# Two reads of a gather's index moved in VectorE's order of work, in the expert stage of a transformer kernel

## The chip, the cores and the metric

The kernel runs on one core of one Trainium2 chip. The metric is the device time of one execution in microseconds (us). The kernel has five instruction queues: TensorE (PE), VectorE (DVE), ScalarE (ACT), GpSimd (POOL) and SyncE (SP), which here only issues DMA transfers. Each runs its instructions in the order written, and they wait for each other by semaphores.

## The reference

512 tokens of width 1024 go through two blocks. The first is pooling and latent attention with a mixture of experts behind it; the second is a gated delta rule beside sparse attention. The change lies in the experts, which compute:

```python
logits = ht @ w_router + b_router               # 32 experts, the best 4 for each token
gates = softmax(top_vals)
def expert_block(xblk, e):                      # rows of the tokens that chose e
    gu = xblk @ w_gate_up[e] + b_gate_up[e]     # 1024 x 2048
    gate = minimum(gu[:, :1024], 7.0)
    up = clip(gu[:, 1024:], -7.0, 7.0)
    act = gate * sigmoid(1.702 * gate) * (up + 1)
    return act @ w_down[e] + b_down[e]          # 1024 x 1024
y = y.at[row_tok].add(row_gate * yb)
```

## The kernel before

Each expert has 12 MB of weights: eight loads of 1 MB for gate and up (c = 0 to 7, one block of 128 input rows each) and four for down (c = 8 to 11). The loads go, one after the other, through six raw slots (c % 6), and a slot's next load is issued once it has been read.

The experts are ordered so that "big" ones (up to 128 tokens) and "small" ones (up to 64) alternate. A turn of the loop (`Fori(0, PAIRS - 1)`, 14 turns, on every engine) does one small and one big expert, and a fifteenth turn is written out behind it. There are two kinds of arithmetic.

- For a **small** expert TensorE multiplies the raw f32 chunks (`gate_up_small` L1795, `down_small` L1833). TensorE itself frees the raw slot (`raw_used`).
- For a **big** expert each f32 chunk is split in two: ScalarE makes a rounded part, hi (L1579), VectorE makes the remainder, lo (L2023), each 128 x 2048, and TensorE multiplies hi and lo (`gate_up` L1767, `first_gate_ups` L1783, `down` L1823). VectorE's lo frees the raw slot (`lo_ready`). There are six buffers each for hi and lo.

In a turn j the parts s = 0 to 11 are split, called hi(s) and lo(s) here: s = 0 to 3 are the down chunks of the big expert of the turn before (its loads 8 to 11), and s = 4 to 11 are the gate and up chunks of this turn's big expert (its loads 0 to 7). TensorE's order in a turn is:

1. `small_turn`: gate and up of the small expert (raw), in it `list_next` behind chunk 4; turn the big expert's rows; wait for `index_ready`; `down` of the earlier big expert with parts 0 to 3, each when its lo is ready.
2. `big_gate_ups`: `first_gate_ups` with parts 4 and 5, then parts 6 and 7, the biases, part 8, `list_next`, parts 9, 10 and 11.
3. turn the next small expert's rows (L1743); wait for `index_ready`; `down_small` of this turn's small expert.

**The index.** Each expert's token rows are gathered from DRAM by GpSimd. VectorE marks the rows (`list_of`), TensorE sums the marks to row numbers (`list_rows`, L1729, in column 0 of PSUM bank 6), VectorE reads that column into the index (`index` L2042 for a big expert, `index_small` L2047 for a small one), and GpSimd gathers by it, once the rows before have been turned on TensorE (`rows_turned`). The down products write bank 6, so TensorE waits for `index_ready` ahead of them.

SyncE's order in a turn: loads 6 and 7 of the big expert and 8 to 11 of the small one, each when one of lo(4) to lo(9) is done; load 0 of the next small expert after lo(10), the store of the big expert's rows (512 KB), load 1 after lo(11); loads 2 to 5 when `down_small` has used its four chunks; loads 6 to 11 when the small expert's gate and up have used theirs; then loads 0 and 1 of the next big expert in the same way, and its loads 2 to 5 after lo(0) to lo(3).

```python
def index(at):
    dve.wait_ge(sig("rows_loaded"), 16 * at)
    dve.wait_ge(sig("index_done"), at)
```

Of the kernel before, what the change touches and what calls it, by code (L numbers as in the profile page):

```python
# [1356 lines left out]
def experts(nc, a, m):  # L1357
# [26 lines left out]
    def first(j):  # L1384

        return CHUNKS * j + CHUNKS
# [12 lines left out]
    def expert_at(eng, at):  # L1399

        return eng.value_load(f["order"][0:1, bass.ds(at, 1)], min_val=0, max_val=E - 2)
# [5 lines left out]
    def flat(ap, h):  # L1407
        return ap[:, 4 * h:4 * h + 4, :].rearrange("p k n -> p (k n)")

    with nc.Block() as block:  # L1410
# [602 lines left out]
        def _(dve):  # L2013
# [7 lines left out]
            def make_lo(n, part, slot, counts=1):  # L2021
                dve.wait_ge(sig("hi_ready"), n + 1)
                V.tensor_tensor(lo[part], raw_slot(m, slot), hi[part].bitcast(F32), ALU.subtract).then_inc(sig("lo_ready"), counts)  # L2023

            def lo_of_pair(j, s):

                make_lo(first(j) + s, s % PARTS, (s + 8 if s < 4 else s - 4) % SLOTS)
# [5 lines left out]
            def list_of(columns, e):  # L2033

                for t in range(T):
                    ins = V.tensor_scalar(hot[:, t, :], columns, m["slot"][:, t, bass.ds(e, 1)], None, ALU.is_equal)
                ins.then_inc(sig("hot_ready"), 1)
# [4 lines that stand above are left out]
                V.tensor_copy(f["index"], bank[6][:, 0:1]).then_inc(sig("index_ready"), 1)  # L2042

            def index_small(at):
                dve.wait_ge(sig("rows_loaded"), 16 * at)
                dve.wait_ge(sig("index_done"), at)
                V.scalar_tensor_tensor(out=f["index"], in0=bank[6][:, 0:1], scalar=2.0, in1=f["half"], op0=ALU.mult, op1=ALU.add).then_inc(sig("index_ready"), 1)  # L2047

            def clip(n):

                wait_used(dve, n)
                for h in range(2):
                    V.tensor_scalar(up[:, h, :], bank[2 + h][:], LIMIT + 1.0, 1.0 - LIMIT, ALU.min, ALU.max).then_inc(sig(f"clipped{h}"), 1)  # L2053

            def gated(b):

                for h in range(2):
                    dve.wait_ge(sig(f"clipped{h}"), b + 1)
                    dve.wait_ge(sig("sigm_ready"), 2 * b + h + 1)
                    V.scalar_tensor_tensor(out=up[:, h, :], in0=sigm[:, h, :], scalar=SIGM_MAX, in1=up[:, h, :], op0=ALU.min, op1=ALU.mult).then_inc(sig("gated"), 1)  # L2060

            def times_gate(b):

                for h in range(2):
                    dve.wait_ge(sig("gated"), 2 * b + h + 1)
                    V.scalar_tensor_tensor(out=act_[:, h, :], in0=bank[h][:], scalar=LIMIT, in1=up[:, h, :], op0=ALU.min, op1=ALU.mult).then_inc(sig(f"act_ready{h}"), 1)

            def clip_small(j):

                wait_raw(dve, j, 7)  # L2070
                V.tensor_scalar(up[:, 0, :], bank[2][:], LIMIT + 1.0, 1.0 - LIMIT, ALU.min, ALU.max).then_inc(sig("clipped_small"), 1)

            def gated_small(j):

                dve.wait_ge(sig("clipped_small"), j + 1)
                dve.wait_ge(sig("sigm_small"), j + 1)
                V.scalar_tensor_tensor(out=up[:, 0, :], in0=sigm[:, 0, :], scalar=SIGM_MAX, in1=up[:, 0, :], op0=ALU.min, op1=ALU.mult).then_inc(sig("gated_small"), 1)

            def times_gate_small(j):

                dve.wait_ge(sig("gated_small"), j + 1)
                V.scalar_tensor_tensor(out=act_[:, 0, :], in0=bank[0][:], scalar=LIMIT, in1=up[:, 0, :], op0=ALU.min, op1=ALU.mult).then_inc(sig("act_small"), 1)

            def rows_lo(n):

                for h in range(2):
                    dve.wait_ge(sig("xT_hi"), 2 * n - 1 + h)
                    V.tensor_tensor(flat(xT_lo, h), bank[5 - h][:], flat(xT_hi, h).bitcast(F32), ALU.subtract).then_inc(sig("xT_lo"), 1)

            def act_lo(h, n):  # L2090
                dve.wait_ge(sig(f"actT_hi{h}"), n)
                V.tensor_tensor(flat(actT_lo, h), bank[4 + h][:], flat(actT_hi, h).bitcast(F32), ALU.subtract).then_inc(sig(f"actT_lo{h}"), 1)  # L2092

            def small_turn(j, last=False):

                at = 2 * j + 3
                if last:
                    list_of(iota, E - 1)
                else:
                    list_of(iota_small, expert_at(dve, at))  # L2100
                act_lo(0, j + 1)
                act_lo(1, j + 1)
                if last:
                    index(at)
                else:
                    index_small(at)
                for s in (0, 1, 2, 3):
                    lo_of_pair(j, s)
                clip_small(j)
                lo_of_pair(j, 4)  # L2110
                gated_small(j)
                rows_lo(j + 2)
                lo_of_pair(j, 5)
                times_gate_small(j)
# [14 lines left out]
            with dve.Fori(0, PAIRS - 1) as j:  # L2129
                small_turn(j)  # L2130
                list_of(iota, expert_at(dve, 2 * j + 4))
                for s in (6, 7, 8, 9, 10):
                    lo_of_pair(j, s)
                index(2 * j + 4)
                lo_of_pair(j, 11)
                clip(first(j) + 11)
                gated(j + 1)
                times_gate(j + 1)

            j = PAIRS - 1  # L2140
            small_turn(j, last=True)
            for s in range(6, CHUNKS):
                lo_of_pair(j, s)
# [1602 lines left out]
```

## Time and profile before

| | |
|---|---|
| median of 3 runs | 1780.13 us (1775.78 to 1780.58) |
| the profiled execution | 1780.13 us, its span 1778.5 us |
| granted TensorE clock, mean | 0.955 of full |
| TensorE busy | 1611.2 us, 91% |
| VectorE busy | 1068.7 us, 60% |
| ScalarE busy | 781.4 us, 44% |
| GpSimd busy | 265.9 us, 15% |
| DMA, mean over the span | 279 GB/s |

The span is what the profiler saw of the execution, from first to last instruction. A matmul's end is modelled, so a busy TensorE is not one at its peak. The expert stage lies between about 270 and 1370 us of the span, and a turn of its loop takes 66 to 69 us in it.

### The profile page before, as it was taken

How to read it: one execution, taken by the hardware profiler on the slowest of the kernel's cores; microseconds unless marked ns; L12 is line 12 of the kernel's file. 1: busy time of each engine (PE TensorE's matmuls, PEld its weight loads, DVE VectorE, ACT ScalarE, POOL GpSimd, SP SyncE). 2: the span in 40 equal slices, each digit the busy share in tenths (PEclk: the TensorE clock that was granted, in tenths of full speed). 3: DMA queues.
4: the chain of work that ended last, by engine and by line, in shares of the span. 5: the costliest groups of instructions: out<-in, count | busy, mean ns of one | idle time of the engine just before them, and what ended most of it. 6: DMA issues, size and time to landing. Idle time of an engine off the chain costs nothing. (4 is left out here: it accounts for less than half of the span.)

```text
span 1778.5 us, 22633 instructions
## 1 busy us (share of the span) xinstructions
PE 1611.2 (91%) x7599; PEld 1089.3 (61%) x7600; DVE 1068.7 (60%) x1418; ACT 781.4 (44%) x996; POOL 265.9 (15%) x348
## 2 busy tenths in 40 slices
PE   6998987999899899899899899899899899998998
PEld 3555455646646656656655645556565468878996
DVE  5466755635635645645645645645588567987663
ACT  5443312533533533533533533534563654436541
POOL 0140321010010010010010010010064000005420
PEclk9997968999999999999999999999999899999999
DMA  6031836999999999999999999999998412201001
GB/s 219 8 117 65 338 139 225 412 393 389 421 395 392 420 393 395 421 396 398 408 394 398 414 393 379 404 394 381 417 387 294 147 62 93 95 25 72 1 25 48
DMA packets 107661, 496.42 MB, mean 279 GB/s; under 512 B 22817, under 2 KB 40846, under 8 KB 57330
## 3 DMA queue, kind: packets, MB, share of 16 engines
q1 hardware_dynamic: 97554, 474.02, 67.0%
q0 software_dynamic: 10048, 21.64, 3.7%
q8 instruction: 33, 0.54, 0.1%
q14 instruction: 26, 0.21, 0.0%
HBM read 476.60 MB, written 19.02 MB: 279 GB/s over the span
## 5 line engine op out<-in xcount | busy, mean ns | idle before, releaser
L2023 DVE TENSOR_TENSOR part<-ring,part 128x2048 fp32r<-128x2048 f32 x138 | 314.6, 2295 | 120.9 <-ACT part L1579 120.7
L1579 ACT ACTIVATE part<-ring 128x2048 fp32r<-128x2048 f32 x136 | 256.8, 1913 | 209.8 <-DMA ring<-in_w_down 174.1
L1823 PE MATMUL bank<-part,actT_hi 128*128 128x512 f32 x544 | 166.9, 433 | 56.1 <-DVE part L2023 55.8
L1767 PE MATMUL bank<-part,xT_hi 128*128 128x512 f32 x816 | 207.3, 396 | 0.0
L2023 DVE TENSOR_TENSOR part<-rest,part 128x2048 fp32r<-128x2048 f32 x64 | 146.0, 2303 | 66.3 <-ACT part L1579 66.3
L1767 PEld LDWEIGHTS bank<-part,xT_hi 128*128 128x128 f32 x816 | 149.7, 188 | 33.0 <-issue 3.9
L1823 PEld LDWEIGHTS bank<-part,actT_hi 128*128 128x128 f32 x544 | 114.5, 214 | 85.6 <-DVE part L2023 52.9
L1795 PE MATMUL bank<-ring,rest 128*64 128x512 f32 x720 | 163.7, 595 | 2.1 <-ACT rest L1599 1.4
L1579 ACT ACTIVATE part<-rest 128x2048 fp32r<-128x2048 f32 x64 | 120.8, 1912 | 21.6 <-DMA rest<-in_w_down 19.6
L1795 PEld LDWEIGHTS bank<-ring,rest 128*64 128x64 f32 x720 | 49.8, 137 | 99.1 <-issue 87.5
L2227 POOL DMA_INDIRECT rest<-h_rows,rest x17 | 17.3, 1019 | 619.2 <-PE bank L1743 582.5
L1767 PE MATMUL bank<-part,xT_lo 128*128 128x512 f32 x408 | 109.2, 390 | 0.0
L1783 PE MATMUL bank<-part,xT_hi 128*128 128x512 f32 x272 | 76.5, 428 | 33.9 <-DVE part L2023 33.1
L1823 PE MATMUL bank<-part,actT_lo 128*128 128x512 f32 x272 | 92.8, 426 | 0.0
L1783 PEld LDWEIGHTS bank<-part,xT_hi 128*128 128x128 f32 x272 | 54.8, 207 | 52.7 <-issue 41.4
L1767 PEld LDWEIGHTS bank<-part,xT_lo 128*128 128x128 f32 x408 | 76.6, 188 | 16.4
L2092 DVE TENSOR_TENSOR actT_lo<-bank,actT_hi 128x512 fp32r<-128x512 f32 x34 | 22.0, 685 | 107.2 <-ACT actT_hi L1604 107.2
L3047 PE MATMUL bank<-hT_hi,w_hi 128*128 128x512 f32 x216 | 85.8, 397 | 0.0
L3047 PE MATMUL bank<-hT_lo,w_hi 128*128 128x512 f32 x216 | 84.2, 390 | 0.0
L3047 PE MATMUL bank<-hT_hi,w_lo 128*128 128x512 f32 x216 | 84.1, 389 | 0.0
L1614 ACT ACTIVATE rest<-bank 128x512 f32<-128x512 f32 x34 | 18.4, 593 | 142.6 <-PE bank L1767 142.6
L2053 DVE TENSOR_SCALAR rest<-bank 128x512 f32<-128x512 f32 x34 | 21.9, 686 | 94.2 <-PE bank L1767 94.2
(554 smaller groups left out, 2817.6 us busy)
## 6 DMA issues: line engine op xcount, KB each, us to landing
ring<-in_w_gate_up SPq DMA_DIRECT2D x194, 1024.0 KB, 9.2
ring<-in_w_down SPq DMA_DIRECT2D x66, 1024.0 KB, 9.2
rest<-in_w_gate_up SPq DMA_DIRECT2D x62, 1024.0 KB, 9.6
rest<-in_w_down SPq DMA_DIRECT2D x62, 1024.0 KB, 9.7
ring<-in_w_in SPq DMA_DIRECT2D x14, 1024.0 KB, 5.1
rest<-in_w_ada SPq DMA_DIRECT2D x8, 1536.0 KB, 6.7
ring<-in_w_out SPq DMA_DIRECT2D x16, 512.0 KB, 6.0
expert_rows<-rest SPq DMA_DIRECT2D x16, 512.0 KB, 7.9
```

Source lines behind the costliest of these rows:

```text
L1579: nc.scalar.activation(hi[part], raw_slot(m, slot), ACT.Copy).then_inc(sig("hi_ready"), counts)
L1614: nc.scalar.activation(sigm[:, h, :], bank[h][:], ACT.Sigmoid, scale=ALPHA).then_inc(sig("sigm_ready"), 1)
L1767: ins = nc.tensor.matmul(bank[g][:], rows[:, c, :], w[:, g * 512:(g + 1) * 512], start=first, stop=last, skip_group_check=True)
L1783: nc.tensor.matmul(bank[g][:], xT_hi[:, c, :], w[:, g * 512:(g + 1) * 512], start=(c == 0 and w is w_hi[0]), stop=False, skip_group_check= ...
L1795: ins = nc.tensor.matmul(bank[2 * u][h * SMALL:(h + 1) * SMALL, :], xT_small[:, c, :], w[:, (2 * u + h) * 512:(2 * u + h + 1) * 512], star ...
L1823: ins = nc.tensor.matmul(bank[6 + g][:], rows[:, n, :], w[:, k, g * 512:(g + 1) * 512], start=first, stop=last, skip_group_check=True)
L2023: V.tensor_tensor(lo[part], raw_slot(m, slot), hi[part].bitcast(F32), ALU.subtract).then_inc(sig("lo_ready"), counts)
L2053: V.tensor_scalar(up[:, h, :], bank[2 + h][:], LIMIT + 1.0, 1.0 - LIMIT, ALU.min, ALU.max).then_inc(sig(f"clipped{h}"), 1)
L2092: V.tensor_tensor(flat(actT_lo, h), bank[4 + h][:], flat(actT_hi, h).bitcast(F32), ALU.subtract).then_inc(sig(f"actT_lo{h}"), 1)
L2227: return pool.indirect_dma_start(out=f["xg"], out_offset=None, in_=m["h2_dram"], in_offset=bass.IndirectOffsetOnAxis(ap=f["index"].bitcast ...
L3047: ins = M.matmul(bank[i % 2][:], w[:, k, o], h[k // 4][:, k % 4, :], start=(k == 0 and h is hT_hi and w is w_hi[n % 2]), stop=(k == KT - 1 ...
```

## The change

VectorE's order of work is changed in two places. In `small_turn` the index of the small expert is read behind lo(0) and lo(1) instead of ahead of them. In the loop the index of the big expert is read behind lo(8) instead of behind lo(10). In the fifteenth turn only the first of the two applies (there with the last expert's `index`). No other engine's program is touched.

```diff
--- before.py
+++ after.py
@@ -2100,11 +2100,13 @@
                     list_of(iota_small, expert_at(dve, at))
                 act_lo(0, j + 1)
                 act_lo(1, j + 1)
+                for s in (0, 1):
+                    lo_of_pair(j, s)
                 if last:
                     index(at)
                 else:
                     index_small(at)
-                for s in (0, 1, 2, 3):
+                for s in (2, 3):
                     lo_of_pair(j, s)
                 clip_small(j)
                 lo_of_pair(j, 4)
@@ -2129,10 +2131,11 @@
             with dve.Fori(0, PAIRS - 1) as j:
                 small_turn(j)
                 list_of(iota, expert_at(dve, 2 * j + 4))
-                for s in (6, 7, 8, 9, 10):
+                for s in (6, 7, 8):
                     lo_of_pair(j, s)
                 index(2 * j + 4)
-                lo_of_pair(j, 11)
+                for s in (9, 10, 11):
+                    lo_of_pair(j, s)
                 clip(first(j) + 11)
                 gated(j + 1)
                 times_gate(j + 1)
```

## Rows read from the trace of the kernel before

**Rows 1.** The page: TensorE's busy time, and GB/s in 40 slices of the span

```profile
PE 1611.2 (91%) x7599; PEld 1089.3 (61%) x7600; DVE 1068.7 (60%) x1418; ACT 781.4 (44%) x996; POOL 265.9 (15%) x348
...
GB/s 219 8 117 65 338 139 225 412 393 389 421 395 392 420 393 395 421 396 398 408 394 398 414 393 379 404 394 381 417 387 294 147 62 93 95 25 72 1 25 48
```

**Rows 2.** Waits, all of TensorE's: waiting <- waited for: us, times, longest

```profile
PE bank L1823 <- DVE part L2023: 55.8, 16, 3.9
PE bank L1783 <- DVE part L2023: 33.1, 16, 3.8
```

**Rows 3.** Timeline of VectorE: start us, us, engine, line, what [idle before <-releaser]

```profile
1002.06 2.28 DVE L2023 TENSOR_TENSOR part<-ring,part 128x2048 fp32r<-128x2048 f32 x1
...
1013.15 4.49 DVE L2023 TENSOR_TENSOR part<-rest,part 128x2048 fp32r<-128x2048 f32 x2 [3.03 <-ACT part L1579]
...
1019.77 0.15 DVE L2042 CAST rest<-bank 128x1 int32<-128x1 f32 x1
1019.84 2.28 DVE L2023 TENSOR_TENSOR part<-ring,part 128x2048 fp32r<-128x2048 f32 x1
...
1045.95 0.16 DVE L2047 SCALAR_TENSOR_TENSOR rest<-bank,rest 128x1 int32<-128x1 f32 x1 [4.60 <-PE bank L1729]
...
1053.66 2.29 DVE L2023 TENSOR_TENSOR part<-ring,part 128x2048 fp32r<-128x2048 f32 x1 [7.55 <-ACT part L1579]
1056.14 2.29 DVE L2023 TENSOR_TENSOR part<-ring,part 128x2048 fp32r<-128x2048 f32 x1 [0.19 <-ACT part L1579]
```

**Rows 4.** Timeline of TensorE in the same turn, columns as in rows 3

```profile
1019.28 0.25 PE L1729 MATMUL bank<-rest 128*128 128x1 f16 x4
1019.40 2.08 PE L1767 MATMUL bank<-part,xT_hi 128*128 128x512 f32 x8
...
1022.23 1.98 PE L1767 MATMUL bank<-part,xT_hi 128*128 128x512 f32 x8
...
1028.20 3.65 PE L1833 MATMUL bank<-ring,rest 128*64 128x512 f32 x16
...
1045.59 0.25 PE L1729 MATMUL bank<-rest 128*128 128x1 f16 x4
...
1056.01 1.19 PE L1823 MATMUL bank<-part,actT_hi 128*128 128x512 f32 x4 [3.84 <-DVE part L2023]
```

**Rows 5.** Timeline of ScalarE, ahead of lo(0)

```profile
1051.71 1.91 ACT L1579 ACTIVATE part<-ring 128x2048 fp32r<-128x2048 f32 x1 [11.20 <-DMA ring<-in_w_down]
```

**Rows 6.** Timeline of the DMA queue: issues; us spans the issues of a row

```profile
1015.61 2.53 SPq L1234 DMA_DIRECT2D rest<-in_w_down  x2
...
1020.01 0.34 SPq L1234 DMA_DIRECT2D ring<-in_w_gate_up  x1
...
1022.28 10.21 SPq L1234 DMA_DIRECT2D ring<-in_w_gate_up  x3
```

**Rows 7.** Windows: busy us by engine, TensorE clock, DMA share, GB/s

```profile
1030.00:1032.00 2.00, 2.00 (x12) 0.69 (x10) 1.92 (x5) 0.00 (x0) 2.00 (x5) 1.00 0.57 127
```

**Rows 8.** Timeline of TensorE: L1783 behind its waits, in six turns

```profile
338.30 2.10 PE L1783 MATMUL bank<-part,xT_hi 128*128 128x512 f32 x8 [2.02 <-DVE part L2023]
...
869.56 3.65 PE L1783 MATMUL bank<-part,xT_hi 128*128 128x512 f32 x8 [2.22 <-DVE part L2023]
...
1004.47 2.10 PE L1783 MATMUL bank<-part,xT_hi 128*128 128x512 f32 x8 [2.56 <-DVE part L2023]
...
1206.99 3.41 PE L1783 MATMUL bank<-part,xT_hi 128*128 128x512 f32 x8 [3.81 <-DVE part L2023]
...
1276.50 2.09 PE L1783 MATMUL bank<-part,xT_hi 128*128 128x512 f32 x8 [2.73 <-DVE part L2023]
...
1308.68 1.63 PE L1783 MATMUL bank<-part,xT_hi 128*128 128x512 f32 x6 [1.16 <-DVE part L2023]
```

**Rows 9.** Timeline of GpSimd: issues of the two gathers

```profile
1029.09 1.01 POOL L2227 DMA_INDIRECT rest<-h_rows,rest  x1 [39.86 <-PE bank L1743]
...
1052.97 1.02 POOL L1520 DMA_INDIRECT rest<-h_rows,rest  x1 [20.82 <-PE bank L1736]
```


## The prediction

> **What bounds the kernel now.** I read the page first: TensorE is busy for 91% of the span, and the transfers of the expert stage run at 379 to 421 GB/s for most of it [rows 1]. Two resources are thus nearly full, and the table of waits has to say who waits for whom. In it TensorE's two largest waits lie in the expert loop, and both are for VectorE's line 2023, the remainder (lo) of a weight chunk: 55.8 us in 16 waits ahead of the down products (L1823) and 33.1 us in 16 ahead of the first gate and up products (L1783) [rows 2]. One turn then has to be followed in the timelines, engine by engine; I take 1004 to 1072 us.
>
> In that turn VectorE makes lo(8) and lo(9) from 1013.15, then lo(10), reads the index at 1019.77 and makes lo(11) from 1019.84 to 1022.12. In the short half it reads the index at 1045.95 after 4.60 us of idling, and makes lo(0) only at 1053.66 and lo(1) at 1056.14 [rows 3]. TensorE lists rows at 1019.28, goes straight on at 1019.40, and starts the small expert's down at 1028.20; it lists again at 1045.59 and starts the big expert's down at 1056.01 after 3.84 us idle [rows 4]. ScalarE, ahead of lo(0), had waited 11.20 us for the transfer of w_down [rows 5]. Why does that transfer come then? The queue issues two loads from 1015.61, one at 1020.01 and three in the 10.21 us from 1022.28: the second and third of those three wait until small down products at 1028.20 have freed raw slots [rows 6]. Just there the DMA engines run dry: 57% busy, 127 GB/s, from 1030 to 1032 [rows 7]. So it is a ring: TensorE reaches the small down, that frees slots, loads 2 to 8 come in at full rate, ScalarE and VectorE split the last of them, and TensorE's down of the big expert follows. A TensorE delay between lo(0) and the small down goes right round this ring. A VectorE delay counts where TensorE catches up with it.
>
> **Part B, the index of the big expert, moved from behind lo(10) to behind lo(8).** Nothing is added or removed: one read of 0.15 us, which pushes the next instruction back by 0.07 us, is passed by two lo of 2.28 us. Its wait is what matters. It needs the list products, which TensorE issues behind the products on part 8, at 1019.28 [rows 4]. VectorE ends lo(8) at 1013.15 + 2.28 = 1015.43, so it now stands until 1019.28 + 0.36 = 1019.64 (0.36 is what passed between list and index in the short half, 1045.59 to 1045.95 [rows 3, 4]). Behind it in VectorE's order stand lo(9), lo(10) and lo(11). lo(9) runs 1019.71 to 1021.99, and TensorE can take it 0.13 us later (as 1002.06 + 2.28 to 1004.47 [rows 3, 8]), at 1022.12. Before, it went on at 1019.40. TensorE waits 2.72 us. Its next chunk takes 2.83 us (1019.40 to 1022.23 [rows 4]), longer than the 2.20 us between the starts of two lo (4.49 for two, 2.29 for one), so lo(10) and lo(11) are in time. The index is not gained by anyone: the gather that it feeds waits for the row turn on TensorE (L1743), and starts at 1029.09 [rows 9]. The loop has 14 turns: 14 x 2.72 = 38.1 us. Bounds: the list comes at the same place in every turn, so only 2.6 to 2.8 us a turn, 36 to 39 us, if it is on the ring; 0 if it is not.
>
> The three loads that wait for lo(9), lo(10) and lo(11) go out at about 1022.0, 1024.2 and 1026.4 instead of near 1018, 1020.0 and 1022.3 [rows 6]. With the store between them (0.5 MB) that is 3.7 MB, 8.7 us at 421 GB/s [rows 1]. Their data flow from about 1024 (a slot freed near 1030 ends the dry spell at 1032, so 2 us from slot to data), and are in near 1033. The slots that start the ring free near 1030 + 2.7 = 1033 and their data flow at 1035. It fits by 1 to 2 us; I put nothing on it, with up to 1 us a turn (14 us) as upper bound.
>
> **Part A, the index of the small expert, moved from ahead of lo(0) to behind lo(1).** The value is ready at 1045.95 and lo(0) starts 7.7 us later, so VectorE gains nothing. But TensorE waits for this index (index_ready) ahead of the down products, since they overwrite the bank in which it stands. It will be read at 1056.14 + 2.29 = 1058.43 less 0.07, done at 1058.51, and the down starts at 1058.64 instead of 1056.01: 2.63 us later. Behind it all of TensorE's order moves, but the next stop absorbs most. There TensorE waits for lo(5), whose time hangs on the transfers and not on TensorE. The 15 waits of the loop's turns and of the last turn sum to 33.1 - 1.16 (the sixteenth, at 1308.68, outside) = 31.9 us [rows 2, 8]; 15 x 2.63 = 39.5. Two of them are longer than 2.63, by 1.18 and 0.10 [rows 8], and give nothing back. So 39.5 - 31.9 + 1.3 = 8.9 us remain. Bounds: 0 (all absorbed) and 39.5 (none).
>
> What else waits: ScalarE's copy of y follows the down's end, so hi(6) and lo(6) come some 2.5 us later, and TensorE needs lo(6) only after both first chunks, about 7 us on: covered. The small gather moves from 1052.97 to about 1058.6 [rows 9]; its rows are turned after the big gate and up products, just ahead of the next small down (1028.20 in this turn [rows 4]), over 30 us later, and its bias loads, 5 us late, are used ahead of the products on part 8, some 20 us on. Nothing.
>
> **The clock.** When TensorE stands, it may come back at the lower of its two levels (1.2 instead of 2.4 GHz): after 2.22 us the eight products took 3.65 us, after 2.73 us 2.09 us [rows 8]. Of nine waits between 2.0 and 2.8 us at L1783 three came back slow. So the new 2.72 us wait of part B costs 14 x 1/3 x 1.55 = 7.2 us (0 to 21.7). The three slow restarts at L1783 with waits of 2.2 to 2.4 us vanish with their waits: -4.7. The wait before the big down grows from 3.8 to 6.5 us; its restart is slow already, in part (four products in 1.19 us [rows 4], 1.8 at the slow rate), so 0 to 0.9 us a turn, I take 0.4: 6.0. Together 8.5.
> The Trainium skill, TensorE: Matmul & The Clock Gate, section "HAM oscillation — how this bites in real kernels", tells of a kernel in which the clock falls in each of its waits and the slow restart is paid every time. By that rule the new wait would cost all of the 21.7 us; the restarts here are mixed, so it stands as a rival.
>
> **Sum.** 38.1 + 8.9 + 8.5 = 55.5 us. The profiled execution took 1780.13 us (span 1778.5), which is also the median of the three: 1835.6, so 1835 us, 3.1% slower.
>
> **The rivals.**
> 1. The clock falls at every new wait. For: four of fifteen did at L1783, all later than 860 us. Against: six of nine of like length did not. Time: 38.1 + 8.9 + 21.7 + 13.5 - 4.7 = 77.5, 1858 us.
> 2. The late loads collide: loads 0 and 1 still occupy the DMA engines when the slots of the small down come free, 1 us a turn. For: the margin is 1 to 2 us. Time: 1835 + 14 = 1849.
> 3. Part A is wholly absorbed and restarts cost nothing: TensorE's delay is part B alone, 1818 us. Against: the mean wait at L1783 is 33.1 / 16 = 2.07 us [rows 2], less than the 2.63.
> 4. The transfers and not TensorE set the turn, so its new waits only shorten the 3.8 us that it stands anyway. For: the DMA engines are nearly full. Against: they run dry at 1030 to 1032 [rows 7], and only TensorE can restart them. Time: 1780 us, no change; it decides if the dry spell were filled in the profile.
> 5. Faster: the early index_small wait, 4.60 us of idle VectorE, holds up lo(0), and moving it frees up to one lo of 2.28 us ahead of the big down: 15 x 2.28 = 34 us less, 1746 us. It decides only if the list came after hi(0), at 1051.71 + 1.91 = 1053.6; it comes 8 us before [rows 4, 5].
>
> **How the numbers follow.** My forecast 0.60, rival 1 0.14, rival 2 0.10, rival 3 0.08, rival 4 0.06, rival 5 0.02. Single runs of this kernel differ by up to 0.3%, so a change below about 0.3% can't be told from none. Slower: 0.92; no difference: 0.06; faster: 0.02. The range reaches down past the case without any clock cost (38.1 + 8.9 - 4.7, 1822) and rival 3, and up to rival 1: 1814 to 1858. It leaves out rivals 4 and 5 and some of the rest.
>
> **What the new profile would show.** Part B: a new wait of TensorE at L1767 for L2023, 14 times, 2.7 us, and idle of some 4 us at VectorE's L2042 for L1729. Part A: the wait at L1823 6 to 6.5 us instead of 3.8, released by L2047 or L2023, the one at L1783 near zero in most turns; no idle at L2047. The turn grows from 67 to near 71 us, the DMA engines' dry spell from 1.5 to 4 or 5 us. I would be wrong if the list products come before VectorE gets to the index (lo(8) late by itself), or if TensorE's waits grow and the turn does not.

## The result, and the profile after

The changed kernel took 1843.35 us (median of 4 runs, 1841.66 to 1846.11) against 1780.36 us: a ratio of 1.0364, interval 1.0344 to 1.0382, so 63 us slower. The forecast was 1835 us, in a range of 1814 to 1858. The profiled execution took 1843.58 us, its span 1841.9 us, 63.4 us more than before.

The page first. TensorE's busy time has hardly grown (1622.8 us for 1611.2), its share has fallen to 88%, and the transfers run more thinly than before [rows 1]: 332 to 422 GB/s in the slices of the expert stage, 15 of them below 370, where none stood below 379.

```profile
PE 1622.8 (88%) x7599; PEld 1098.3 (60%) x7600; DVE 1069.8 (58%) x1418; ACT 780.4 (42%) x996; POOL 286.3 (16%) x348
...
GB/s 211 40 82 124 318 86 332 340 416 347 364 411 351 365 391 348 412 366 343 414 359 356 422 354 369 402 358 360 411 377 291 223 88 69 92 46 69 1 24 46
```

TensorE's waits answer to [rows 2]. The wait ahead of the down products is now put down to the two index reads (L2047, and once L2042), and there is a new one at L1767 of 35.9 us in 14 times. That at L1783 is left outside the turns alone, and 5.5 us are new waits for loads at the small expert's gate and up products (L1795; it was 0.7 us before).

```profile
PE bank L1823 <- DVE rest L2047: 86.6, 14, 6.5
PE bank L1767 <- DVE part L2023: 35.9, 14, 2.6
...
PE bank L1823 <- DVE rest L2042: 6.3, 1, 6.3
...
PE bank L1795 <- DMA ring<-in_w_gate_up: 5.2, 10, 0.6
...
PE bank L1783 <- DVE part L2023: 1.4, 1, 1.4
...
PE bank L1795 <- DMA rest<-in_w_gate_up: 0.3, 1, 0.3
```

One turn on VectorE, as in [rows 3]: the small index is read behind lo(1), at 1037.88; the big one, behind lo(8) of 1059.78, after 4.20 us of standing. Behind it lo(9), then lo(10) and lo(11) in one row.

```profile
1033.19 2.29 DVE L2023 TENSOR_TENSOR part<-ring,part 128x2048 fp32r<-128x2048 f32 x1 [11.80 <-ACT part L1579]
1035.67 2.29 DVE L2023 TENSOR_TENSOR part<-ring,part 128x2048 fp32r<-128x2048 f32 x1 [0.18 <-ACT part L1579]
1037.88 0.15 DVE L2047 SCALAR_TENSOR_TENSOR rest<-bank,rest 128x1 int32<-128x1 f32 x1
1038.15 2.29 DVE L2023 TENSOR_TENSOR part<-rest,part 128x2048 fp32r<-128x2048 f32 x1
...
1059.78 2.29 DVE L2023 TENSOR_TENSOR part<-rest,part 128x2048 fp32r<-128x2048 f32 x1 [0.86 <-ACT part L1579]
1066.27 0.16 DVE L2042 CAST rest<-bank 128x1 int32<-128x1 f32 x1 [4.20 <-PE bank L1729]
1066.38 2.29 DVE L2023 TENSOR_TENSOR part<-rest,part 128x2048 fp32r<-128x2048 f32 x1
1068.59 4.49 DVE L2023 TENSOR_TENSOR part<-ring,part 128x2048 fp32r<-128x2048 f32 x2
```

And on TensorE, as in [rows 4]. The list products at 1065.91 are followed by 2.56 us of nothing; the eight products behind them take 2.87 us and come back slow. The down products start at 1038.16, 5.95 us after the last product. The first gate and up products (1051.23) have no wait at all.

```profile
1025.64 0.25 PE L1729 MATMUL bank<-rest 128*128 128x1 f16 x4
...
1038.16 2.07 PE L1823 MATMUL bank<-part,actT_hi 128*128 128x512 f32 x4 [5.95 <-DVE rest L2047]
...
1051.23 1.98 PE L1783 MATMUL bank<-part,xT_hi 128*128 128x512 f32 x8
...
1065.91 0.25 PE L1729 MATMUL bank<-rest 128*128 128x1 f16 x4
1068.73 2.87 PE L1767 MATMUL bank<-part,xT_hi 128*128 128x512 f32 x8 [2.56 <-DVE part L2023]
...
1079.16 3.65 PE L1833 MATMUL bank<-ring,rest 128*64 128x512 f32 x16
```

The queue's issues, as in [rows 6]: load 11 goes out with the second issue of the row at 1062.23, which now lasts 6.93 us instead of 2.53, so near 1068.8; loads 0 and 1 at 1071.04 and 1073.24. The windows below (busy us of the engines, TensorE clock, DMA share, GB/s) show what that does: a second dry spell, 22% and 23% busy, from 1066 to 1070, beside the old one at the small down products [rows 7], which is as deep as it was.

```profile
1062.23 6.93 SPq L1234 DMA_DIRECT2D rest<-in_w_down  x2
1071.04 0.34 SPq L1234 DMA_DIRECT2D ring<-in_w_gate_up  x1
...
1073.24 10.21 SPq L1234 DMA_DIRECT2D ring<-in_w_gate_up  x3
```

```profile
1080.00:1082.00 2.00, 2.00 (x12) 0.72 (x10) 2.00 (x5) 0.41 (x1) 1.95 (x3) 1.00 0.57 152
...
1066.00:1068.00 2.00, 0.16 (x5) 0.07 (x3) 1.73 (x2) 0.00 (x0) 0.00 (x0) 1.00 0.22 90
1068.00:1070.00 2.00, 1.27 (x5) 1.10 (x6) 2.00 (x2) 0.00 (x0) 0.00 (x0) 0.96 0.23 33
```

To see where the 63 us lie, I cut each of the loop's 14 turns at TensorE's own marks in the timeline, and took means (us a turn). W1 is the idle time ahead of the big down products (L1823), D these products, W2 the idle time ahead of L1783, G from there to the list products, W3 the idle time ahead of the products on part 9, H from their start to the small down products (L1833), S from there to the end of the row turn ahead of W1 (L1736). With W2 at zero, D runs to the start of L1783.

| kernel | W1 | D | W2 | G | W3 | H | S | turn |
|---|---|---|---|---|---|---|---|---|
| before | 3.54 | 12.97 | 2.09 | 15.25 | 0 | 8.80 | 24.07 | 66.96 |
| changed | 6.18 | 13.38 | 0 | 14.68 | 2.57 | 9.64 | 24.59 | 71.40 |

The turn is 4.44 us longer, 62.2 us in 14 turns: all of it but 1 us. W1 +2.64 and W2 -2.09 are part A, W3 +2.57 is part B. D +0.41, G -0.57 and H +0.84 are slower or faster restarts, together +0.68. S +0.52 is the wait for loads. (The rest, 0.12, lies between the marks.) In the kernel before, D and W2 together come to 14.7 to 15.3 us in every turn, while D alone runs from 11.2 to 14.0: what a slow restart at the down products cost there came out of W2. With W2 at zero it does not.

### The profile page after: what moved, and what is told of

Same layout as the page of the kernel before. It is cut to its first block and busy times, and to the rows that moved or that the text cites. A ratio compares the mean times of both kernels' runs of the same rounds, so it can differ in the third digit from the quotient of the medians.

```text
span 1841.9 us, 22633 instructions
## 1 busy us (share of the span) xinstructions
PE 1622.8 (88%) x7599; PEld 1098.3 (60%) x7600; DVE 1069.8 (58%) x1418; ACT 780.4 (42%) x996; POOL 286.3 (16%) x348
## 5 line engine op out<-in xcount | busy, mean ns | idle before, releaser
L1823 PE MATMUL bank<-part,actT_hi 128*128 128x512 f32 x544 | 175.0, 450 | 95.6 <-DVE rest L2047 86.6
L1767 PE MATMUL bank<-part,xT_hi 128*128 128x512 f32 x816 | 214.2, 406 | 35.9 <-DVE part L2023 35.9
L1767 PEld LDWEIGHTS bank<-part,xT_hi 128*128 128x128 f32 x816 | 153.9, 193 | 72.0 <-DVE part L2023 37.2
L1823 PEld LDWEIGHTS bank<-part,actT_hi 128*128 128x128 f32 x544 | 119.5, 223 | 126.6 <-DVE part L2023 89.8
L1795 PE MATMUL bank<-ring,rest 128*64 128x512 f32 x720 | 164.8, 596 | 6.8 <-DMA ring<-in_w_gate_up 5.2
L1579 ACT ACTIVATE part<-rest 128x2048 fp32r<-128x2048 f32 x64 | 120.6, 1908 | 11.2 <-DMA rest<-in_w_down 9.2
L1767 PE MATMUL bank<-part,xT_lo 128*128 128x512 f32 x408 | 114.5, 404 | 0.0
L1795 PEld LDWEIGHTS bank<-ring,rest 128*64 128x64 f32 x720 | 49.1, 137 | 106.4 <-issue 84.1
L2230 POOL DMA_INDIRECT rest<-h_rows,rest x17 | 18.7, 1099 | 577.5 <-PE bank L1743 534.0
L1823 PE MATMUL bank<-part,actT_lo 128*128 128x512 f32 x272 | 95.8, 437 | 0.0
L1520 POOL DMA_INDIRECT rest<-h_rows,rest x15 | 35.6, 2373 | 376.5 <-DVE rest L2047 374.2
L1767 PEld LDWEIGHTS bank<-part,xT_lo 128*128 128x128 f32 x408 | 80.3, 197 | 17.9
L1527 POOL DMA_DIRECT2D rest<-gate_up_biases x128 | 66.0, 530 | 37.1 <-PE bank L1736 32.4
L1783 PE MATMUL bank<-part,xT_hi 128*128 128x512 f32 x272 | 69.1, 397 | 2.2 <-DVE part L2023 1.4
```

The source lines that it names most:

```text
L1520: pool.indirect_dma_start(out=xg[:, 0:512], out_offset=None, in_=h2_halves, in_offset=bass.IndirectOffsetOnAxis(ap=f["index"].bitcast(U32) ...
L1527: pool.dma_start(f["b_rows"][32 * g:32 * g + 3, :], parts[:, g * 512:(g + 1) * 512]).then_inc(sig("biases_loaded"), 16)
L1579: nc.scalar.activation(hi[part], raw_slot(m, slot), ACT.Copy).then_inc(sig("hi_ready"), counts)
L1767: ins = nc.tensor.matmul(bank[g][:], rows[:, c, :], w[:, g * 512:(g + 1) * 512], start=first, stop=last, skip_group_check=True)
L1783: nc.tensor.matmul(bank[g][:], xT_hi[:, c, :], w[:, g * 512:(g + 1) * 512], start=(c == 0 and w is w_hi[0]), stop=False, skip_group_check= ...
L1795: ins = nc.tensor.matmul(bank[2 * u][h * SMALL:(h + 1) * SMALL, :], xT_small[:, c, :], w[:, (2 * u + h) * 512:(2 * u + h + 1) * 512], star ...
```

## The experiments

Each ran beside the kernel before on the same chip (medians 1778.7 to 1779.6 us). The same cuts, means a turn, for every kernel; the last column is the ratio to the kernel before with its interval. In e6 and e10 the list products stand ahead of part 8, so the products on part 8 count in H and not in G:

| kernel | W1 | D | W2 | G | W3 | H | S | turn | ratio |
|---|---|---|---|---|---|---|---|---|---|
| e1, part A alone | 6.20 | 13.23 | 0 | 14.68 | 0 | 8.80 | 24.11 | 67.25 | 1.0042 (1.0024 to 1.0059) |
| e2, part B alone | 3.64 | 13.27 | 1.86 | 14.81 | 2.57 | 9.92 | 24.33 | 70.77 | 1.0334 (1.0313 to 1.0355) |
| e3, half moves | 3.81 | 13.18 | 1.01 | 14.81 | 0 | 8.83 | 25.60 | 67.48 | 1.0047 (1.0030 to 1.0065) |
| e4, lo(5) first | 3.55 | 13.03 | 0.89 | 14.81 | 0 | 8.80 | 24.11 | 65.41 | 0.9895 (0.9874 to 0.9916) |
| e5, changed, store early | 6.03 | 13.15 | 0 | 14.68 | 2.56 | 9.99 | 24.03 | 70.81 | 1.0328 (1.0303 to 1.0354) |
| e6, part B, list early | 3.74 | 13.03 | 2.12 | 12.38 | 0 | 11.53 | 24.88 | 67.92 | 1.0093 (1.0072 to 1.0115) |
| e7, changed, lo(5) first | 6.16 | 13.38 | 0 | 14.68 | 2.57 | 9.64 | 24.54 | 71.32 | 1.0360 (1.0337 to 1.0383) |
| e8, lo(5) first, store early | 3.50 | 12.72 | 1.23 | 14.81 | 0 | 8.80 | 24.10 | 65.39 | 0.9868 (0.9846 to 0.9889) |
| e9, half moves, store early | 3.65 | 13.04 | 1.15 | 14.82 | 0 | 8.83 | 24.02 | 65.73 | 0.9925 (0.9900 to 0.9951) |
| e10, as e6, store early | 3.50 | 13.19 | 1.86 | 12.16 | 0 | 11.53 | 24.03 | 66.51 | 0.9984 (0.9966 to 1.0001) |
| e11, before, store early | 3.50 | 13.05 | 2.01 | 15.15 | 0 | 8.80 | 24.03 | 66.79 | 0.9997 (0.9982 to 1.0013) |
| e12, half moves, lo(5) first, store early | 3.73 | 12.84 | 0.92 | 14.82 | 0 | 8.85 | 24.06 | 65.43 | 0.9881 (0.9863 to 0.9900) |

### e1: part A alone

```diff
                 act_lo(1, j + 1)
+                for s in (0, 1):
+                    lo_of_pair(j, s)
                 if last:
                     index(at)
                 else:
                     index_small(at)
-                for s in (0, 1, 2, 3):
+                for s in (2, 3):
                     lo_of_pair(j, s)
```

> Part A alone: the small expert's index behind lo(1), the big expert's where it was. Theory (ring with a second stop): TensorE's wait ahead of the down products grows by 2.6 us a turn to about 6.1, the wait at the first gate and up products shrinks from 2.1 to near 0, so about 0.5 us a turn is left, 3 to 10 us in all with the clock. Rival (each added wait counts in full): 15 x 2.6 = 39 us slower. Rival (wholly absorbed): within 3 us of before.

1784.42 us, ratio 1.0042. As the theory had it: W1 grows by 2.66, W2 vanishes, and the two rivals (39 us, and within 3 us) are out, the second one narrowly: the interval begins at 4 us. In its waits:

```profile
PE bank L1823 <- DVE rest L2047: 86.8, 14, 6.5
...
PE bank L1783 <- DVE part L2023: 1.9, 1, 1.9
```

### e2: part B alone

```diff
-                for s in (6, 7, 8, 9, 10):
+                for s in (6, 7, 8):
                     lo_of_pair(j, s)
                 index(2 * j + 4)
-                lo_of_pair(j, 11)
+                for s in (9, 10, 11):
+                    lo_of_pair(j, s)
```

> Part B alone: the big expert's index behind lo(8), the small one's ahead of lo(0). Theory: a new wait of 2.57 us at TensorE's products on part 9 in 14 turns, 36 us, and 8 to 18 us of slower clock and late loads on top, 44 to 54 us slower; with part A's alone it adds up to the 63 us of both. Rival (the transfers set the turn): the wait ahead of the down products shrinks by as much as the new one adds, and the time is that of before.

1835.17 us, ratio 1.0334, about 59 us (56 by the medians; the 14 turns of the trace are 53 us longer): more than the 44 to 54 expected. The new wait is 35.9 us in 14 times, as in the changed kernel, and W1 has not shrunk by it (3.64 for 3.54), which puts out the rival by which the transfers set the turn. The rest is H, +1.12 a turn (10 of 14 restarts behind the new wait are slow here), S +0.26 and D +0.30; against it stand G -0.44 and W2 -0.23. Parts A and B add up: 0.42% and 3.34% against the 3.64% of both.

```profile
PE bank L1823 <- DVE part L2023: 58.4, 16, 3.9
PE bank L1767 <- DVE part L2023: 35.9, 14, 2.6
PE bank L1783 <- DVE part L2023: 28.2, 16, 2.5
...
PE bank L1795 <- DMA ring<-in_w_gate_up: 3.1, 8, 0.6
```

### e3: both moved by less

```diff
                 act_lo(1, j + 1)
+                lo_of_pair(j, 0)
...
-                for s in (0, 1, 2, 3):
+                for s in (1, 2, 3):
                     lo_of_pair(j, s)
...
-                for s in (6, 7, 8, 9, 10):
+                for s in (6, 7, 8, 9):
                     lo_of_pair(j, s)
                 index(2 * j + 4)
-                lo_of_pair(j, 11)
+                for s in (10, 11):
+                    lo_of_pair(j, s)
```

> Both indices moved by less: the small one behind lo(0) instead of lo(1), the big one behind lo(9) instead of lo(8). Theory: what counts is whether the lo that is pushed back is the next one that TensorE needs. lo(10) then ends near 1022.0 on the clock of the turn shown, TensorE needs it at 1022.2; the down products start 0.15 us later. So 0 to 4 us slower in all. Rival (cost in proportion to the delay of the lo or of the index): about half of the 63 us, 30 us slower.

1787.87 us, ratio 1.0047: outside both numbers. TensorE has no new wait at L1767, so the theory is right on the place that it spoke of, and wrong in that it asked only who needs the lo next. S has grown by 1.53: TensorE now waits 13.9 us in 30 times for loads at the small gate and up products.

```profile
PE bank L1823 <- DVE rest L2047: 53.4, 14, 4.0
PE bank L1783 <- DVE part L2023: 17.4, 16, 1.7
PE bank L1795 <- DMA ring<-in_w_gate_up: 12.1, 24, 0.6
...
PE bank L1795 <- DMA rest<-in_w_gate_up: 1.8, 6, 0.4
```

A lo that ends later also frees its raw slot later. lo(10) and lo(11) are 2.2 us late, so load 1 is issued 3.8 us ahead of the small down products instead of 5.9, and lands 4.3 us behind their start instead of 2.8 (means of 14 turns). Loads 0 and 1, with the store between them, are then still running when the small down products free the slots for loads 2 to 5. There is a second difference, that I had not looked for: W2 is 1.08 us shorter. It is taken up with e9.

### e4: lo(5) first, in the kernel before

```diff
                 lo_of_pair(j, 4)
                 gated_small(j)
-                rows_lo(j + 2)
                 lo_of_pair(j, 5)
+                rows_lo(j + 2)
                 times_gate_small(j)
```

> The kernel before with one other edit: VectorE makes lo(5) ahead of the two rows_lo instead of behind them. Theory (a TensorE wait between lo(0) and the small down goes round the ring): lo(5) is ready about 1.2 us earlier, the 2.1 us wait at the first gate and up products shrinks to about 0.9, 1.2 us a turn, 10 to 18 us faster, unless the transfers, dry for only about 1.5 us a turn, take part of it back. Rival (the transfers set the turn): same time as before, the wait only moves to the down products.

1760.33 us, ratio 0.9895: 19 us faster, a little more than the 10 to 18 expected. W2 falls by 1.20, G by 0.44 (no slow restart is left at L1783) and the turn by 1.55; W1 stays at 3.55. A stop of TensorE between lo(0) and the small down products does go round the ring, in both directions.

```profile
PE bank L1823 <- DVE part L2023: 56.1, 16, 3.9
PE bank L1783 <- DVE part L2023: 15.2, 14, 1.9
```

### e5: the changed kernel, store early

```diff
                     wait_lo(sp, first(j) + 4 + c - SLOTS)
                     load_chunk(sp, a, m, e if c < 8 else before, c, c % SLOTS)
+                    if c == 9:
+                        store_big(j)
...
                     load_chunk(sp, a, m, e, c, c)
-                    if c == 0:
-                        store_big(j)
```

> The changed kernel, and the 512 KB store of the big expert's rows issued behind load 9 instead of behind load 0, so that the late loads 11, 0 and 1 have the DMA engines for themselves. Theory (the 5.2 us of new waits at the small expert's gate products are late loads that collide with loads 2 to 7): these waits go below 2 us in all, and the time falls by 3 to 7 us to 1836 to 1840. Rival (they come from something else, such as TensorE simply catching up with the stream): no change, 1843.

1838.43 us, ratio 1.0328 against the changed kernel's 1.0364; the intervals overlap, so the 5 us are likely and not sure. The waits are plain: those for loads at L1795 fall from 5.5 to 0.5 us, S from 24.59 to 24.03. H rises meanwhile (9.64 to 9.99): 10 of 14 restarts behind W3 are slow, for 7 of 14 in the changed kernel. The two costs shut each other out, as it seems. In the changed kernel the seven turns with a slow H (10.4 us) have S at 23.97, and the seven with a fast one (8.8) have S at 24.5 to 25.9: a TensorE that comes back slow gives the loads the time that they need.

```profile
PE bank L1767 <- DVE part L2023: 35.9, 14, 2.6
...
PE bank L1795 <- DMA ring<-in_w_gate_up: 0.5, 1, 0.5
```

### e6: part B, with the list products early

On top of e2:

```diff
                 biases(i)
-                gate_up(first(j) + 8, 2, 4)
                 if more:
                     list_next(i)
+                gate_up(first(j) + 8, 2, 4)
```

> Part B alone (the big expert's index behind lo(8)), and TensorE's four list products moved ahead of its products on part 8 instead of behind them. Theory (it is the distance from the list products to the index that costs): the list is then done near lo(8)'s end, VectorE stands at most 1 us, lo(9) is in time, no wait at the products on part 9: within 5 us of before. Rival (an index between lo(8) and lo(9) costs by itself, wherever the list is): 50 us or more slower, as part B alone.

1796.33 us, ratio 1.0093. The index stands where part B puts it, and the wait at L1767 is gone. VectorE stands 1.32 us at it instead of 4.20:

```profile
1025.39 2.29 DVE L2023 TENSOR_TENSOR part<-rest,part 128x2048 fp32r<-128x2048 f32 x1 [3.01 <-ACT part L1579]
1029.01 0.16 DVE L2042 CAST rest<-bank 128x1 int32<-128x1 f32 x1 [1.32 <-PE bank L1729]
1029.12 2.29 DVE L2023 TENSOR_TENSOR part<-rest,part 128x2048 fp32r<-128x2048 f32 x1
```

So the 2.57 us come from the distance between the list products and the index, and some 42 of part B's 59 us hang on it. But 17 us stay where I allowed 5. S is 0.81 longer, the late loads again: 11 us of the 13 by which the 14 turns of the trace are longer. In four turns the restart at L1783 is slow, but so it is in the kernel before, and that is no new cost.

```profile
PE bank L1783 <- DVE part L2023: 33.0, 16, 2.7
...
PE bank L1795 <- DMA ring<-in_w_gate_up: 7.1, 14, 0.6
```

### e7: the changed kernel, lo(5) first

The edit of e4 on the changed kernel.

> The changed kernel, and VectorE makes lo(5) ahead of the two rows_lo. Theory (part A's late start of the down products has eaten the wait at the first gate and up products): nothing is left there to gain, so the edit that took 19 us off the kernel before takes off less than 3 us here, 1840 to 1844. Rival (the two waits are independent): 19 us off, 1825.

1844.57 us, ratio 1.0360, the changed kernel's own. What was worth 19 us before is worth nothing where the down products start late: W2 was zero already.

### e8: lo(5) first, store early

The edits of e4 and e5 on the kernel before.

> The kernel before with lo(5) ahead of the two rows_lo and the store of the big rows behind load 9. Theory: the store only helps where late loads collide, which they hardly do in the kernel before (0.7 us of such waits): 1758 to 1762, the same as with lo(5) first alone. Rival (the stream sets part of the turn and the store's place in it matters): 5 us or more off or on.

1756.99 us, ratio 0.9868: the lowest median of all, 1 us below the 1758 to 1762 expected. Against e4 that is 3 us by the medians and 5 by the ratios, and the intervals overlap, so that the store's place is worth anything here is not shown.

### e9 and e10: the store early under e3 and e6

> The half moves (small index behind lo(0), big index behind lo(9)), and the store of the big rows behind load 9. That kernel without the store's move was 0.47% slower than before, with TensorE waiting 13.9 us for loads at the small expert's gate products instead of 0.7. Theory (loads 0 and 1, issued 2.2 us late, collide with the store and with loads 2 to 7): the waits at the small gate products go below 4 us and the time comes to within 0.2% of before, or a little below it. Rival (the down products' later start, 0.15 us a turn, and something else make the 8 us): still 0.4 to 0.5% slower.

> Part B alone with the list products ahead of part 8, and the store of the big rows behind load 9. Without the store's move it was 0.93% slower, with no wait at part 9 and 7.3 us of waits for loads at the small gate products. Theory (loads 11, 0 and 1 are 1.3 us late and collide): those waits go below 2 us, 5 to 12 us of the 17 are given back, 0.3 to 0.6% slower or less is left for slower restarts at the first gate and up products. Rival (the list products' new place costs by itself): still 0.9% slower.

e9: 1766.46 us, ratio 0.9925; e3 without the store's move had 1.0047, so 21 us are the collision. e10: 1775.36 us, ratio 0.9984, of 1.0093: all of the 17 us came back, where 5 to 12 were expected. In both S is back at 24.02 to 24.03, and the waits for loads at 0.5 us. From e9:

```profile
PE bank L1823 <- DVE rest L2047: 51.1, 14, 4.0
PE bank L1783 <- DVE part L2023: 21.3, 16, 3.4
...
PE bank L1795 <- DMA ring<-in_w_gate_up: 0.5, 1, 0.5
```

Late loads are thus a cost of the change that has nothing to do with TensorE's own waits. But e9 gave more than it was to give: it is faster than the kernel before, by 13 us.

### e11 and e12: what the half moves themselves do

e11 is the kernel before with the edit of e5, e12 is e9 with the edit of e4.

> The kernel before, and only the store of the big rows moved behind load 9. Theory A (the store matters where loads are late, and the gain of 1.2% that the half moves took from it was the undone collision and no more): within 0.3% of before. Theory B (the store between loads 0 and 1 costs the stream in every kernel, TensorE is held a little at the first gate and up products): 0.3 to 1.0% faster, as the half moves with it were 0.75% faster than before.

> The half moves, lo(5) ahead of the two rows_lo, and the store behind load 9. If the half moves cost nothing once the late loads don't collide, it is as fast as without them, 1755 to 1760 us, 1.3% faster than before. If the later issue of loads 0 and 1 or the 0.15 us at the down products still costs: 1762 to 1768.

e11: 1780.03 us, ratio 0.9997. The store's place is worth nothing where the loads are in time, and the 0.7% by which e9 beats e11 are the half moves'. They lie in W2 (2.01 to 1.15) and in G (15.15 to 14.82: three slow restarts at L1783 are gone). The place is seen at ScalarE, in its waits for the last two w_down loads, first in the kernel before, then in e2, where the big index alone is moved, then in e1, where the small one alone is moved (the changed kernel has the same line):

```profile
ACT part L1579 <- DMA rest<-in_w_down: 19.6, 16, 1.5
```

```profile
ACT part L1579 <- DMA rest<-in_w_down: 20.4, 16, 1.5
```

```profile
ACT part L1579 <- DMA rest<-in_w_down: 9.2, 16, 0.6
```

In the kernel before the small index is ready early, so GpSimd's gather (and four bias loads behind it) goes out 0.4 us ahead of lo(0) [rows 9], into the stream of loads that ScalarE waits for. With the small index behind lo(0) it goes out 3.2 us behind lo(0)'s start, with it behind lo(1) 5.7 us (means of 14 turns). The last w_down load is issued 5.5 us ahead of lo(0) in e11 and in e9 alike; it lands 6.1 us behind lo(0)'s start in e11 and 5.4 in e9. In the turn at 985 us of the kernel before, hi(3) waits 1.47 us for its load; in e9 it waits 0.57:

```profile
993.30 1.92 ACT L1579 ACTIVATE part<-rest 128x2048 fp32r<-128x2048 f32 x1 [1.47 <-DMA rest<-in_w_down]
```

```profile
983.93 1.92 ACT L1579 ACTIVATE part<-rest 128x2048 fp32r<-128x2048 f32 x1 [0.57 <-DMA rest<-in_w_down]
```

lo(3), lo(4) and lo(5) follow each other from there, so in the mean of 14 turns lo(5) comes 0.7 us sooner in e9 than in e11; the other 0.15 of W2 are the later start of the down products. That the big index has no part in it is shown by e1 and e2. No run moved the gather alone; that it is the gather, and not something else about the small index's place, is argued from these rows and not shown by itself. e12: 1761.22 us, ratio 0.9881, between the two ranges that were expected, and 4 us from e8, within what the intervals leave open. With lo(5) first there is nothing more to gain from the gather: lo(5) then waits for hi(5), which starts 13.8 us behind hi(0) in e8 and in e12.

## Why the prediction came out as it did

**The ring** (a TensorE delay between lo(0) and the small down goes right round). Right: W3 is in the turn at full price in e2, what is left of W1 and W2 is in it in e1, less what G gave back, and e4 takes 1.2 us out of W2 and 1.55 out of the turn. Rival 4, the transfers set the turn, would have shrunk W1 in e2; it stayed.

**Part B, 38.1 us.** The wait came at the forecast place in all 14 turns: 35.9 us, 2.57 each for 2.72. Behind lo(9) TensorE went on after 0.06 us where I had taken 0.13. e6 shows that the distance to the list products is the cause.

**Part A, 8.9 us.** W1 +2.64 for the forecast 2.63; W2 from 2.09 to 0; 14 x 0.55 = 7.7 us left. In e1 the turn is longer by only 0.29 us, since G is 0.57 shorter; that is 4 us in the loop, and the ratio's interval says 4 to 10. Rival 3 (nothing left) is close to what e1 measured, and wrong in the sum, for restarts did cost.

**What else waits: the gather, costed at nothing.** It costs nothing, but its later start is not without effect, and the prediction had not looked for one. With it ScalarE's waits for the last w_down loads fall from 19.6 to 9.2 us. In the changed kernel this gain is hidden, since W2 is zero anyway.

**The clock, 8.5 us.** D +0.41, G -0.57, H +0.84 make 0.68 a turn, 9.5 us. The sum came close by luck, since two errors in it nearly cancel. The new wait cost 11.8 us and not 7.2, seven of fourteen restarts being slow and not one in three. The removed one gave back 8.0 and not 4.7: four slow restarts went and not three, and 0.13 us in each turn besides. The down products cost 5.7 for 6.0. Here are three of the fourteen restarts at part 9, to be read with [rows 8]: the same wait, and 2.64, 2.11 and 3.50 us for the same first eight products. The granted clock in the 3.5 us from their start is 0.70, 1.00 and 0.55 of full speed, where 0.50 is the lower level of 1.2 GHz; in the 5 us of work ahead of the wait it is 1.00 each time.

```profile
355.08 2.64 PE L1767 MATMUL bank<-part,xT_hi 128*128 128x512 f32 x8 [2.57 <-DVE part L2023]
```

```profile
784.84 2.11 PE L1767 MATMUL bank<-part,xT_hi 128*128 128x512 f32 x8 [2.57 <-DVE part L2023]
```

```profile
997.80 3.50 PE L1767 MATMUL bank<-part,xT_hi 128*128 128x512 f32 x8 [2.57 <-DVE part L2023]
```

Rival 1, slow at every new wait, is half true of the changed kernel, and more than half true of e2 and e5 (10 of 14). The kernel that the Trainium skill tells of (TensorE: Matmul & The Clock Gate, "HAM oscillation — how this bites in real kernels") pays the slow restart at each of its waits, and these last about 3 to 5 us. The new waits here last 2.57, and it was paid at half of them. At the waits of 4.9 to 6.5 us ahead of the changed kernel's down products the trace agrees: in all 14 turns the granted clock is 0.50 to 0.52 in the first 3 us of the products.

**The late loads, put at nothing.** This is the term that was mis-sized. I had found 1 to 2 us of room and set 0, with 1 us a turn (rival 2) as bound. S is 0.52 us a turn longer, 7.3 us, and e5 takes this back by moving one store. The room had been worked out from an even 421 GB/s, which had load 1 in as the slots came free. Load 1 landed 3.3 us behind the start of the small down products, for 2.8 in the kernel before, and 0.8 in e5 (means of 14 turns). The other terms came to 35.9 + 7.7 + 9.5 = 53.1 for 55.5; with the 7.3 they are 60.4, and the 1.7 between the marks make up the 62 of the turns.

**The signs that I named.** The wait at L1767, the idle of some 4 us at L2042 (4.20), W1 of 6.2 in the mean (6 to 6.5 was said; single turns have 4.9 to 6.5), W2 at zero and the turn at 71 us are all there. The dry spell at the small down products was to grow to 4 or 5 us. It did not (57% in 1080 to 1082); a second one stands ahead of it, at 1066 to 1070, since load 11 had to wait for lo(9).

**Rival 5**, faster because the early index held up lo(0): e1 shows no idle at L2047 and no earlier lo(0), and is slower.

## What to carry to other kernels

An instruction that waits costs nothing by itself; it costs what stands behind it on its engine. Ask of each instruction that is pushed back both who reads its result and what it frees: here the remainder that came late held up TensorE (2.57 us a turn), and the raw slot that came free late cost up to 1.5 us a turn even where TensorE had its data in time (e3). Before moving a wait for another engine's product, measure the distance from that product to the new place; and where a stop is followed by another that it can eat up, only the excess counts, in a saving (e7) as in a loss (e1).

## What the runs showed of the hardware that I had not expected

The same idle time of 2.57 us was followed by a slow restart in 7 of 14 turns of the changed kernel, and in 10 of 14 of e2 and of e5. A slow one cost about 1.6 us (H at 10.4 instead of 8.8), and the granted clock shows it (0.55 to 0.72 of full speed in the 3.5 us from the restart in those seven turns, 1.00 in the others). A gather of 256 KB and its small bias loads, issued into a stream of 1 MB loads, went with 0.7 us more of waiting at the last w_down load (ScalarE's waits of 1.2 us for it in the mean of 14 turns, 0.6 where the gather was issued 3.6 us later against lo(0)). That the gather is the cause is argued, as said above.
